# A decoder layer on eight cores: the order of the first weight tiles, the DRAM-to-DRAM casts, and the engine that issues the early bf16 stores

## What was changed

Three things, and one beside them. (1) In `first_groups` the two uses of a shared tile follow each other, block 1 is no longer one tile behind, and the steps of block 1's first norm stand earlier; SyncE loads block 1's x once block 0's x has landed, where it waited for the weight of use 5. (2) All tiles of the second FFN (n odd) are cast from DRAM to DRAM, the odd ones beside n = 4 and now closer together, the even ones beside n = 6; before, the even ones were stored out of W at n = 3. (3) Stores of uses ahead of `("gate", 1, 0)`, the second FFN of block 0, are issued by SyncE. (4) The steps `qm` and `yc` of the last block's attention run on ScalarE, as those of the other blocks do, where VectorE ran them.

```diff
 def first_groups():
-    both = [(0, EARLY)] + [t for f in range(EARLY, NF - 1) for t in ((0, f + 1), (2, f))] + [(2, NF - 1)]
+    both = [(n, f) for f in range(EARLY, NF) for n in (0, 2)]
     G = first_tiles(tile_groups(alone + both))
+    for f in range(1, 5):
+        G[8 * f + 7][1].extend(square(4, 2 * f - 2) + square(4, 2 * f - 1))
+    G[8 * 4 + 7][1].extend(total(4))
+    G[8 * 5 + 3][1].extend(root(4))
     for k in range(8):
-        G[8 * 3 + 7 + 3 * k][1].extend(square(4, k))
-    G[8 * 6 + 5][1].extend(total(4))
-    G[8 * 6 + 7][1].extend(root(4))
-    for k in range(8):
-        G[8 * 7 + 4 + 2 * k][1].append(("hn", 4, k))
+        G[8 * 5 + 7 + 2 * k][1].append(("hn", 4, k))
...
 def copied(w):
-    return w[0] in ("gate", "up", "dn") and w[1] == 1 and w[2] % 2 == 1
+    return w[0] in ("gate", "up", "dn") and w[1] == 1
+def copy_group(w):
+    return 0 if w[1] == 0 else 1 if w[2] % 2 else 2
...
-_later = [weight_of(u) for u in USES if u[1] == 1 and u[0] in ("gate", "up", "dn") and copied(weight_of(u))]
-_beside = [u for u in USES if u[1] == 4 and u[0] in ("gate", "up", "dn")]
-for _i, _w in enumerate(_later):
-    COPY_AT[_beside[2 * _i]] = _w
+for _group, _n in ((1, 4), (2, 6)):
+    _later = [weight_of(u) for u in USES if u[1] == 1 and u[0] in ("gate", "up", "dn") and copy_group(weight_of(u)) == _group]
+    _beside = [u for u in USES if u[1] == _n and u[0] in ("gate", "up", "dn")]
+    for _i, _w in enumerate(_later):
+        COPY_AT[_beside[_i + _i // 2]] = _w
...
+    by_sync = USE_INDEX["gate", 1, 0]
+    def stored(i):
+        return S["W%d" % (i % NW)].at("stored", i) if i < by_sync else S["Wst%d" % (i % NW)].at(i)
...
         # ScalarE's qm and yc
-            if c >= 28:
-                return
...
         # VectorE
-        def qm(c, g): ...
-        def yc(c): ...
...
         # gpsimd_program, in the loop over USES
-            if i >= 6 and USES[i - 6] in BY_CAST and is_stored(USES[i - 6]):
+            if i - 6 >= by_sync and USES[i - 6] in BY_CAST and is_stored(USES[i - 6]):
                 q.wait_ge(*landed(USES[i - 6]))
                 src, dst = weight(USES[i - 6], scr)
                 p.dma_start(out=src, in_=dst).then_inc(*S["Wst%d" % ((i - 6) % NW)].dma(i - 6))
...
         # sync_program
-            q.wait_ge(*landed(USES[5]))
+            for k in range(4):
+                q.wait_ge(*S["xin%d" % k].all())
             load_x(1)
...
         # sync_program, in the loop over USES
+            if 6 <= i < by_sync + 6 and USES[i - 6] in BY_CAST and is_stored(USES[i - 6]):
+                q.wait_ge(*landed(USES[i - 6]))
+                src, dst = weight(USES[i - 6], scr)
+                sp.dma_start(out=src, in_=dst).then_inc(*S["W%d" % ((i - 6) % NW)].dma("stored", i - 6))
```

More of the change, by code:

```diff
@@ L179 @@
 DMAS = (
-    ["cg", "csp", "cpl", "xend", "copy0", "copy1", "fst", "tabld", "selm", "wtv", "wtr", "ptv", "ptr", "wtvst", "wtrst"]
+    ["cg", "csp", "cpl", "xend", "copy0", "copy1", "copy2", "fst", "tabld", "selm", "wtv", "wtr", "ptv", "ptr", "wtvst", "wtrst"]
     + ["xld%d" % k for k in (1, 2)]
@@ L338, in first_groups @@
     alone = [(0, f) for f in range(EARLY)]
-    both = [(0, EARLY)] + [t for f in range(EARLY, NF - 1) for t in ((0, f + 1), (2, f))] + [(2, NF - 1)]
+    both = [(n, f) for f in range(EARLY, NF) for n in (0, 2)]
     G = first_tiles(tile_groups(alone + both))
+    for f in range(1, 5):
+        G[8 * f + 7][1].extend(square(4, 2 * f - 2) + square(4, 2 * f - 1))
+    G[8 * 4 + 7][1].extend(total(4))
+    G[8 * 5 + 3][1].extend(root(4))
     for k in range(8):
-        G[8 * 3 + 7 + 3 * k][1].extend(square(4, k))
-    G[8 * 6 + 5][1].extend(total(4))
-    G[8 * 6 + 7][1].extend(root(4))
-    for k in range(8):
-        G[8 * 7 + 4 + 2 * k][1].append(("hn", 4, k))
-    G[100][1].append(("wst",))
-    G[108][1].append(("tab",))
+        G[8 * 5 + 7 + 2 * k][1].append(("hn", 4, k))
+    G[64][1].append(("wst",))
+    G[72][1].append(("tab",))
     for i in range(6):
-        G[136 + 16 * i][1].append(("tabl", i))
-    G[256][1].extend([("tabs",), ("qf", 0)])
+        G[104 + 16 * i][1].append(("tabl", i))
+    G[224][1].extend([("tabs",), ("qf", 0)])
     return G
@@ L1633, in yb2 @@
             v.tensor_tensor(out=ybb[:, 256 * g:256 * g + 256], in0=y_of(g), in1=stp[:].rearrange("p h d -> p (h d)"), op=ALU.add).then_inc(*S["yb2"].up(c, g))
[L1635 to L1648, removed]
         def oa(b, d):
@@ L1658, in vector_program @@
                   imp3=lambda c, g: imp(c, g, 3), max1=max1, mrep=mrep, max2=max2, ns=ns, coef=coef, yb0=yb0, wrec=wrec, wcoef=wcoef, wtmp=wtmp, yb1=yb1,
-                  srec=srec, scoef=scoef, stmp=stmp, yb2=yb2, qm=qm, yc=yc, oa=oa))
+                  srec=srec, scoef=scoef, stmp=stmp, yb2=yb2, oa=oa))
     def gpsimd_program(q):
@@ L1734, in gpsimd_program @@
                 w = COPY_AT[u]
-                p.dma_start(out=tile_in(w, scr), in_=tile_in(w, dr)).then_inc(*S["copy%d" % w[1]].dma(w))
+                p.dma_start(out=tile_in(w, scr), in_=tile_in(w, dr)).then_inc(*S["copy%d" % copy_group(w)].dma(w))
             if u not in BY_CAST:
@@ L1743, in gpsimd_program @@
                 if is_stored(USES[i - NW]):
-                    q.wait_ge(*S["Wst%d" % (i % NW)].at(i - NW))
+                    q.wait_ge(*stored(i - NW))
             src, dst = weight(u, dr)
@@ L1825, in sync_program @@
             if copied(weight_of(u)):
-                q.wait_ge(*S["copy%d" % (u[1] % 2)].all())
+                q.wait_ge(*S["copy%d" % copy_group(weight_of(u))].all())
             else:
                 i0 = USE_INDEX[STORED_AT[weight_of(u)]]
-                q.wait_ge(*S["Wst%d" % (i0 % NW)].at(i0))
+                q.wait_ge(*stored(i0))
             q.wait_ge(*used(USES[i - NW]))
             if is_stored(USES[i - NW]):
-                q.wait_ge(*S["Wst%d" % (i % NW)].at(i - NW))
+                q.wait_ge(*stored(i - NW))
             src, dst = weight(u, scr)
@@ L1838, in sync_program @@
         for nm in DMAS:
-            q.wait_ge(*S[nm].all())
+            if S[nm].val:
+                q.wait_ge(*S[nm].all())
     programs = (tensor_program, scalar_program, vector_program, gpsimd_program, sync_program)
```

## What the kernel has to compute

```python
h = rms_norm(x);  x = x + 0.5 * swiglu(h, ffn1_w_gate, ffn1_w_up, ffn1_w_down)
h = rms_norm(x);  proj = h @ w_in          # columns for gMLP, q, k, v of three branches, gates
y_a = gmlp_mixer(gelu(z_a), ...)           # 8 heads, chunks of 128 positions
y_b = nsa_mixer(q, k_c, v_c, k_s, v_s, k_w, v_w, g, ...)   # compressed, selected, window attention
x = x + concat([y_a, y_b]) @ w_out
h = rms_norm(x);  x = x + 0.5 * swiglu(h, ffn2_w_gate, ffn2_w_up, ffn2_w_down)
x = rms_norm(x)
# ffn: 1024 -> 2816 -> 1024; swiglu = (silu(h @ w_gate) * (h @ w_up)) @ w_down
```

## Baseline

| | before |
|---|---|
| time, median of 3 runs | 2986.54 us (2980.67 to 3147.83) |
| profiled execution, its own time | 3004.33 us |
| its span (slowest core, core 6) | 3002.7 us |
| spans of the eight cores | 2953.6 to 3002.7 us |
| PE, ACT, DVE, POOL busy | 96%, 51%, 46%, 10% |
| granted TensorE clock, core 6 | 0.979 |
| DRAM traffic | 447.56 MB read, 60.36 MB written |

### One profiled run, no edit

The page is one execution under the profiler, slowest core; times in us unless marked ns, Lnnn a source line. Parts: engine busy times, 40 slices in busy tenths (PEclk is TensorE's granted clock), DMA queues, the critical chain, the costliest instruction groups (busy, mean ns, idle before and its releaser), DMA issues.

```text
span 3002.7 us, 58207 instructions; the slowest of 8 cores (2953.6 to 3002.7 us)
## 1 busy us (share of the span) xinstructions
PE 2891.9 (96%) x18982; PEld 1412.8 (47%) x18982; DVE 1387.6 (46%) x2966; ACT 1519.5 (51%) x2784; POOL 295.3 (10%) x531
## 2 busy tenths in 40 slices
PE   6999899998999999999999999999999999999998
PEld 2444444454444544455444554445544555445543
DVE  3333563544535554554645436454364543543253
ACT  2115451443425652366525765267752688569831
POOL 4321322212120000001000010000100000000000
PEclk8889999999999999999999999999999999999999
DMA  8978989978794454534453345532445323431254
GB/s 161 177 137 166 189 165 160 177 169 204 185 212 136 119 169 143 160 96 149 130 185 113 88 146 160 160 99 82 140 159 164 95 80 105 147 95 55 68 168 129
DMA packets 219211, 423.53 MB, mean 141 GB/s; under 512 B 28803, under 2 KB 49667, under 8 KB 217324
## 3 DMA queue, kind: packets, MB, share of 16 engines
q1 hardware_dynamic: 159468, 286.86, 32.6%
q0 software_dynamic: 56432, 130.71, 22.5%
q10 hardware_dynamic: 3024, 2.25, 0.4%
HBM read 447.56 MB, written 60.36 MB: 169 GB/s over the span
## 4 chain that ended last, share of the span: by engine, by line
PE 85%; DMA 7%; DVE 3%; issue 2%; ACT 1%; POOL 1%; DVEq 0%; SPq 0%; ACTq 0%; POOLq 0%
PE psb L918 19%; PE psb L942 19%; PE psb L929 19%; PE psb L1073 10%; PE psb L1099 6%; PE psb L1125 3%; PE psb L956 2%; PE psb L1075 2%; DMA W<-wu 2%; PE psb L972 2%; PE psb L980 1%; DMA W<-wo 1%; DVE rstd L1411 1%; DMA W<-wfm 1%; DVE QS L1467 1%
## 5 line engine op out<-in xcount | busy, mean ns | idle before, releaser
L1305 ACT ACTIVATE PT<-psb 128x512 bf16<-128x512 f32 x1452 | 822.0, 599 | 395.0 <-PE psb L1073 300.9
L918 PE MATMUL psb<-hF,W 128*128 128x512 bf16 x2640 | 713.5, 383 | 6.9 <-DVE actT L1448 2.3
L929 PE MATMUL psb<-hF,W 128*128 128x512 bf16 x2640 | 712.7, 384 | 7.5 <-DMA W<-wu 5.9
L942 PE MATMUL psb<-actT,W 128*128 128x512 bf16 x2640 | 661.7, 384 | 4.1 <-DMA W<-scr_wd 2.1
L1432 DVE SCALAR_TENSOR_TENSOR th<-th,psb 128x512 f32<-128x512 f32 x352 | 241.8, 687 | 605.4 <-ACT th L1207 604.9
L1207 ACT ACTIVATE th<-psb 128x512 f32<-128x512 f32 x352 | 210.0, 597 | 584.0 <-PE psb L918 574.1
L1073 PE MATMUL psb<-QS,KS 128*128 128x512 bf16 x1056 | 395.9, 379 | 0.9 <-ACT PT L1305 0.6
L1099 PEld LDWEIGHTS psb<-Vs,PT 128*128 128x128 bf16 x4224 | 264.4, 98 | 235.2 <-issue 8.3
L929 PEld LDWEIGHTS psb<-hF,W 128*128 128x128 bf16 x2640 | 243.6, 98 | 252.1 <-issue 37.6
L942 PEld LDWEIGHTS psb<-actT,W 128*128 128x128 bf16 x2640 | 241.5, 99 | 245.1 <-issue 35.4
L918 PEld LDWEIGHTS psb<-hF,W 128*128 128x128 bf16 x2640 | 240.4, 98 | 240.0 <-issue 33.5
(11 more groups left out here) (196 smaller groups left out, 2591.7 us busy)
## 6 DMA issues: line engine op xcount, KB each, us to landing
W<-scr_wg SPq DMA_DIRECT2D x282, 256.0 KB, 2.8
W<-scr_wu SPq DMA_DIRECT2D x282, 256.0 KB, 2.9
W<-scr_wd SPq DMA_DIRECT2D x200, 256.0 KB, 3.0
W<-scr_wd SPq DMA_DIRECT2D x100, 192.0 KB, 2.7
W<-scr_wfm SPq DMA_DIRECT2D x72, 256.0 KB, 5.4
W<-wd POOLq DMA_DIRECT2D x56, 256.0 KB, 7.4
W<-scr_w SPq DMA_DIRECT2D x56, 256.0 KB, 5.6
outT<-xb POOLq DMA_DIRECT2D x56, 256.0 KB, 3.9
```

Source lines behind the costliest of these rows:

```text
L918: mm = pe.matmul(psb[bank_of["gate", n, f]][:, :], lhsT=wt[:, k, :], rhs=norm_source(ni)[:, k, :], start=k == 0, stop=k == 7)
L929: mm = pe.matmul(psb[bank_of["up", n, f]][:, :], lhsT=wt[:, k, :], rhs=norm_source(ni)[:, k, :], start=k == 0, stop=k == 7)
L942: mm = pe.matmul(psb[bank_of["dn", n, d]][:, :], lhsT=wt[:, f - 8 * s, :], rhs=acts(n, f), start=f == 0, stop=f == NF - 1)
L1305: act.activation(out=PT[t % 6][:, :], in_=psb[bank_of["sc", t]][:, :], func=AF.Exp, scale=0.125).then_inc(*S["ex"].up(t))
```

## A guess before measuring

The prediction took TensorE to bound the kernel almost everywhere; a gain of 10 to 16 us less a loss of 3 to 12 us, about 6 us in the middle, gave 2980 us, with a range of 2958 to 3006 us.

## On the chip

The kernel now needs 1.0% more time.

The changed kernel took 3019.96 us, the median of six runs (3004.61 to 3483.51), and the profiled execution 3013.23 us with a span of 3011.6 us. In a good part of the runs on either side one die had a lower clock and the time was longer (six runs of the kernel before have a median of 3254.53 us), so every comparison from here on goes by the other runs. Of the changed kernel these are four, with a median of 3009.55 us, of the kernel before two, 2986.54 and 2980.67 us: the ratio to before is 1.010, interval 1.0078 to 1.0122. The change made the kernel about 1% slower; the prediction was 2980 us, with 3006 us as its upper end.

What follows compares the result with a forecast made beforehand.

Steps and rivals of the forecast that it cites:

- GpSimd no longer waits for landed tiles, the stores leave its queue: Late-weight waits up to 900 us: GpSimd issues loads sooner, gaining a third to a half of 21.6 us, 7 to 11 us.
- the wait of 8.6 us for wo: Largest of three TensorE waits for late weights up to 900 us, together 21.6 us, a third to a half gained.
- The strongest way to the other side is SyncE's order: First 300 us: loads behind stores awaiting casts, and early x, starve TensorE; loss could be 40 us; over 2% slower: 0.04.
- From 100 to 200 us TensorE has no idle time: From 100 to 200 us, DMA engines 0.87 busy: no TensorE idle time for the new order to fill, no gain.
- The even tiles are no longer stored at n = 3: Block 1's second FFN, 800 to 900 us: 34 even tiles not stored, worth 3 to 5 of 7.3 us idle.
- Block 1's x comes earlier and competes with the first weights: At the first weights: 2 MB of x, some 12 us of transfer, mostly paid before; a loss of 3 to 8 us.
- The new order gives nothing: From 100 to 200 us: TensorE has no idle time for the new order to fill, so no gain.
- Twelve small steps on ScalarE in the last attention: Last attention: 12 steps go to ScalarE, which waits 10.5 us for scores; a cost of 0 to 4 us.

## Looking back

### Why the prediction was wrong

The main cause of the measured loss of 1% is the part that moves the early bf16 stores from GpSimd's queue to SyncE's. With that part alone put into the kernel before, it became 0.9% slower (1.0072 to 1.0109); with that part alone taken out of the changed kernel, it was 0.3% faster than before (ratio 0.9967, 0.9954 to 0.998). With the stores left on SyncE and both of the waits below taken away, it took 2983.4 and 2982.9 us, as with the stores on GpSimd (2983.1 us). It acts in two places. (A stretch here is the time between the starts of two numbered weight loads of TensorE, 18982 in all, as the median of the eight cores.)

**The wait that the stores stand behind.** SyncE works in program order, and ahead of block 0's output projection it waits for the end of the down projection n = 2 before it loads block 2's x. In the kernel before nothing urgent stood behind that wait, from 297 to 387 us on its slowest core (L942 is the down projection there):

```profile
SPq L61 <- PE psb L942: 90.8, 1, 90.8
```

Now the stores of the last six down weights do, and GpSimd may not refill their buffers with wo weights until they are stored: GpSimd stood 29.2 us, TensorE 11.5 us on the slowest core, and the stretch took 54.1 us in place of 41.8. With the x loads moved behind those six stores it took 41.7 us, and the kernel came down to a ratio of 1.0025.

**The tables.** With the stores on SyncE's queue the bias table loads on ScalarE's queue landed in 28.1 us in place of 16.3, VectorE stood 9.8 us (core 0; 16.1 on core 1) at the step that reads them, ahead of the activations that TensorE needs, and the last shared tiles took 39.7 us in place of 29.6. With that step 40 groups later the tables were as late, and the stretch took 29.5 us. In the kernel before with the stores on SyncE, where the step stood in its old place, VectorE stood 9.3 us at it (core 0) and the stretch took 45.5 us.

The two places make 22.4 us by the medians of the cores, and 23.9 us against the changed kernel with the stores on GpSimd (39.7 less 28.1, 54.1 less 41.8). The times say nearly the same: 3009.55 us less 2983.08 us with the stores on GpSimd, 26.5 us, and in the kernel before the stores on SyncE alone cost 26 us (3018.68 against 2992.33 us). These parts, 0.9% lost and 0.3% won, add up to 0.6%, which is what the changed kernel loses against the later runs of the kernel before (2992.33 and 2991.49 us); the 1.010 goes by two of its runs, 2986.54 and 2980.67 us.

The steps of the prediction, one by one:

- *GpSimd no longer waits for landed tiles, the stores leave its queue: a gain of 7 to 11 us.* This is the step that failed, in sign: the part alone cost 0.9%, about 26 us, since the stores stood behind a wait of SyncE and delayed the tables. It also took the wait of 8.6 us for wo as one that a freer GpSimd would shorten; that wait stood in block 1's output projection, behind all of the stores moved. What shortened that stretch was, for 7.4 of its 10.8 us, the closer casts: with them spaced as before it took 87.6 us (91.0 before, 80.2 changed), and three cores waited 3.9 to 9.8 us for wo again. What gave the other 3.4 us was not tried.
- *The strongest way to the other side is SyncE's order.* The right mechanism for one of the two places, and it was there to be counted: in the program the stores stand behind SyncE's wait of 90.8 us for the down projection, which cost nothing in the kernel before. It was given little weight and a time of 3047 us, and tied to late casts, x and weights in the first 300 us; the costs were found at 390 us, where the stores stand behind a wait for TensorE, and at 160 us, where it is the tables that come late, of which it said nothing. The range, up to 3006 us, had no room for it.
- *From 100 to 200 us TensorE has no idle time.* This was read from the slowest core, one of two with a granted clock of 0.81 there. On cores 0, 3 and 5, at 1.00, TensorE was busy for 94.9, 93.4 and 98.6 of these 100 us with the DMA engines 0.97 to 0.98 busy, so there was little room for later transfers.
- *The even tiles are no longer stored at n = 3: 3 to 5 us of the idle time from 800 to 900 us.* Right: the second FFN of block 1 went from 100.4 to 96.1 us, and the DMA engines' share there fell from 0.93 to 0.73.
- *Block 1's x comes earlier and competes with the first weights: a loss of 3 to 8 us. The new order gives nothing.* No loss is seen: the stretch up to load 470 took 138.6 to 143.0 us in the six traces with the new order and the earlier x, and 142.0 and 138.5 us in the two without them. The two were not tried apart.
- *Twelve small steps on ScalarE in the last attention: 0 to 4 us.* The end (loads 15000 to 18981) took 533.0 us before and 531.1 after: no loss. In the kernel before with the stores moved it took 532.4 us, in the six traces with these steps on ScalarE 529.8 to 531.1 us; no run had them alone.
- *The closer casts beside n = 4* had no term. They gave 7.4 us in block 1's output projection and cost 5.9 us where n = 4 begins, so this hardly moved the sum.

By the Trainium skill, DMA: Bandwidth & Descriptors, section "Queues, rings and completion order", each DMA engine goes round the queues that have work, packet by packet, and SyncE and ScalarE have a queue each on the same 16 engines. The traces agree as far as they go: the tables, on a queue whose own work is the same, landed in 28.1 us with the stores on SyncE's queue and in 16.5 us with the same stores on GpSimd's (the changed kernel, core 0), and in 28.0 and 16.3 us in the kernel before. With two busy queues before and three after, an equal round would stretch the tables by 1.5, an estimate of 24 us from that page's rule and the 16.3 us of the trace; the measured 28.1 us is more.

### What to carry to other kernels

Before a DMA is moved to another engine's program, read what that engine waits for in program order around its new place, and who waits for the DMA to land: a wait that cost nothing while the engine had nothing to do, here SyncE's for the end of a down projection, becomes a stall of the weight ring. An engine whose queue looks idle is not free capacity: its transfers take their share of the same DMA engines from loads on other queues. A load that is read at a fixed step with little slack turns that into a wait of a whole engine. Here the last of the tables was issued at 143.2 us and read at 166.3 us (core 0 of the kernel before); the tables took up to 18.7 us to land there, and up to 33.8 us after the change. Fix the order first and measure again; the stretch between two numbered weight loads shows which of several effects a run has removed, where the total is too coarse. It is as sharp as the cores agree on it: block 0's output projection took 41.7 to 41.8 us on every core of the kernel before, the stretch up to load 470 138.6 to 150.1 us.

### What the runs showed of the hardware

- A change of queue alone, with the same bytes, moved the landing times of others. In the changed kernel (core 0, stores on GpSimd's queue and on SyncE's) the tables went from 16.5 to 28.1 us, the stores of gate tiles from 16.1 to 10.3 us, and the float32 gate tiles that GpSimd loads from 21.1 to 31.0 us. In the kernel before the tables went from 16.3 to 28.0 us as well, but the stores on that core from 17.7 to 20.8 us and the float32 gate tiles from 21.0 to 17.5 us. So the tables lose each time; what the others gain or lose differs from core to core (core 5 of the kernel before: stores of gate tiles from 16.1 to 11.0 us, float32 gate tiles from 17.8 to 23.0 us).
- In a stall the granted clock falls and is lower for a while after it: on core 0 of the changed kernel TensorE stood for wo from 391 to 404 us, and from 397 to 410 us it was granted 0.50 of full speed, 1.2 GHz, then 1.00, 2.4 GHz, again. In the kernel with the x loads moved the same core had 1.00 from 370 to 430 us. On core 0 the wait itself was 12.9 us, and the stretch around it (loads 1700 to 1900) 57.8 us in place of 41.7, so 16.1 us longer.
- From the start of its work to about 260 us two cores of the kernel before (6 and 7) had, but for short dips, a granted clock of 0.81, between the levels of 1.2 and 2.4 GHz, while core 5 beside them had 1.00 from 100 us on, at the same work; in the changed kernel it was cores 4 and 5, to about 220 us. The slowest core of each trace is one of them (core 6, 3002.7 us, and core 5, 3011.6 us), but core 4 of the changed kernel took only 2969.7 us.
